# Short and long query tiles in turn in a prompt-attention stage

## What was changed

The units of pairs 0 to 6 come in the order i = 0, 4, 1, 5, 2, 6, 3, 7; pair 7 keeps 0 to 7. VectorE masks first in its step and takes the copies and the reciprocals of the unit before behind it when the tile is short (i < 4 in pairs 0 to 6); otherwise its order is reciprocals, mask, copies (until now copies, reciprocals, mask in every step). The A heads issue all score pieces of a long tile before the turns (two pieces before, two after until now), as the B heads did already. In a step that turns a long A tile, the values of the unit u - 4 stand between its first two and its last two groups. In pairs 0 to 6 each unit's scores wait for the masks of the unit just before. The waits for finished halves of a pair follow the new order.

```diff
--- before.py
+++ after.py
@@ -467,8 +467,20 @@
 
         def unit_at(u):
 
-            pair, i = divmod(u, 8)
+            pair, at_ = divmod(u, 8)
+            i = at_ if pair == 7 else at_ // 2 + 4 * (at_ % 2)
             return pair, pair // 4, i, P * (i + 1)
+
+        def finished_half(u):
+
+            pair, at_ = divmod(u, 8)
+            return {(3 if pair == 7 else 6): (pair, 0), 7: (pair, 1)}.get(at_)
+
+        def values_until(pair, g):
+            return 8 * pair + (8 if g else 4 if pair == 7 else 7)
+
+        def short(step):
+            return step < UNITS - 8 and unit_at(step)[2] < 4
 
         def head_rows(s):
             return slice(64 * s, 64 * s + 64)
@@ -593,19 +605,26 @@
                 k_copy(0, r)
             dve.wait_ge(mask_loaded, 32)
             for step in range(UNITS + OUT_LAG):
-                if 0 <= step - TURN_LAG < UNITS:
-                    gather(step - TURN_LAG)
-                if 0 <= step - 1 < UNITS:
-                    weights(step - 1)
-                if step < UNITS:
+                if short(step):
                     masked(step)
+                    if 0 <= step - TURN_LAG:
+                        gather(step - TURN_LAG)
+                    if step:
+                        weights(step - 1)
+                else:
+                    if 0 <= step - 1 < UNITS:
+                        weights(step - 1)
+                    if step < UNITS:
+                        masked(step)
+                    if 0 <= step - TURN_LAG < UNITS:
+                        gather(step - TURN_LAG)
                 if 0 <= step - 1 < UNITS:
                     combine(step - 1)
                 if step < UNITS and next_round(step) and next_round(step)[1] >= 2:
                     k_copy(*next_round(step))
                 done = step - OUT_LAG
-                if done >= 0 and done % 4 == 3:
-                    low(done // 8, done // 4 % 2)
+                if done >= 0 and finished_half(done):
+                    low(*finished_half(done))
                 if step == UNITS - 1:
                     unit_low(dve, 0, 0, ws[0])
                 if step == UNITS:
@@ -701,7 +720,7 @@
             def out(pair, g):
 
                 mix, j = divmod(pair, 4)
-                act.wait_ge(values_done, 8 * pair + 4 * g + 4)
+                act.wait_ge(values_done, values_until(pair, g))
                 if mix:
                     act.activation(osq[:, j, g * 512:(g + 1) * 512], ps[:, 6 + g], ACT.Square).then_inc(head_squares_ready, 1)
                 dst = ob[:, j, g * 512:(g + 1) * 512] if mix else xn[:, j, 0, g * 512:(g + 1) * 512]
@@ -716,8 +735,8 @@
                 if next_round(step) and next_round(step)[1] < 2:
                     q_copy(*next_round(step))
                 done = step - OUT_LAG
-                if done >= 0 and done % 4 == 3:
-                    out(done // 8, done // 4 % 2)
+                if done >= 0 and finished_half(done):
+                    out(*finished_half(done))
                 if step == 60:
                     act.wait_ge(dec_stored, 2 * DB)
                     act.wait_ge(scores_done, 56)
@@ -768,7 +787,7 @@
                 if i == 0 and pieces[0] == (0, 0):
                     for part in range(2):
                         pe.wait_ge(qk_ready[part], 2 * pair + 2)
-                masked_before = 8 * pair + (0, 0, 1, 2, 4, 5, 6, 7)[i]
+                masked_before = 8 * pair + (0, 0, 1, 2, 4, 5, 6, 7)[i] if pair == 7 else u
                 if masked_before:
                     pe.wait_ge(scores_masked, 2 * masked_before)
                 for c0, s in pieces:
@@ -817,7 +836,7 @@
                 turn_qk(0, r)
             for step in range(UNITS + VALUE_LAG):
                 pieces = score_pieces(step) if step < UNITS else []
-                early = 4 if step < UNITS and unit_at(step)[1] else 2
+                early = 4
                 scores(step, pieces[:early])
                 if step == UNITS:
                     pe.wait_ge(scores_masked, 2 * UNITS)
@@ -829,9 +848,13 @@
                     first = 1 if unit_at(u)[1] else 2
                     turn_p(u, groups[:first])
                     scores(step, pieces[early:])
+                    between = groups[first:] and not unit_at(u)[1] and step >= VALUE_LAG
+                    if between:
+                        values(step - VALUE_LAG)
                     if groups[first:]:
                         turn_p(u, groups[first:])
                 else:
+                    between = False
                     scores(step, pieces[early:])
                 if step < UNITS and next_round(step):
                     turn_qk(*next_round(step))
@@ -841,7 +864,7 @@
                     head_sums(pe, 3)
                 if step >= UNITS + 2:
                     head_broadcast(pe, step - UNITS - 2)
-                if 0 <= step - VALUE_LAG < UNITS:
+                if 0 <= step - VALUE_LAG < UNITS and not between:
                     values(step - VALUE_LAG)
             for w in range(2, 4):
                 head_broadcast(pe, w)
@@ -1053,7 +1076,7 @@
 
             for u in range(UNITS):
                 pair, mix, i, n = unit_at(u)
-                if i == 3:
+                if u % 8 == 3:
                     pool.wait_ge(mask_loaded, 32)
                     move_window(pair)
                 for s in range(1 if mix else 2):
```

## The program it belongs to

```python
def dilated_attn_prompt(q, k, v):                 # mixer A, 8 heads of 64
    qf = q.astype(jnp.float32) * HEAD_DIM ** -0.5
    ...
    res = [dilated_branch_prompt(qf, kf, vf, w, d) for w, d in DIL_PAIRS]
    return combine_branches([r[0] for r in res], [r[1] for r in res])

def diff_attn_prompt(q, k, v, lam):               # mixer B, 4 heads of 2 x 64
    ...
        p1 = jax.nn.softmax(jnp.where(causal, jnp.einsum('bqhd,bkhd->bhqk', qb[..., :HEAD_DIM], k1), NEG), axis=-1)
        p2 = jax.nn.softmax(jnp.where(causal, jnp.einsum('bqhd,bkhd->bhqk', qb[..., HEAD_DIM:], k2), NEG), axis=-1)
        return jnp.einsum('bhqk,bkhd->bqhd', p1 - lam * p2, vf)
```

## Baseline

| | |
|---|---|
| median of three runs | 2561.03 us |
| profiled execution, its own time | 2561.25 us |
| its span in the trace | 2559.3 us |
| TensorE busy over the span | 2466.2 us (96%) |
| VectorE, ScalarE, GpSimd busy over the span | 1060.0, 675.8, 196.9 us |
| TensorE busy, 571 to 604 us (A heads) | 27.46 of 33 us |
| VectorE busy, same stretch | 18.17 of 33 us |
| TensorE busy, 700 to 730 us (B heads) | 26.86 of 30 us |
| VectorE busy, same stretch | 24.13 of 30 us |
| granted clock in both stretches | 1.00 |

### One profiled run, no edit

The page is one execution under the profiler, slowest core; times in us unless marked ns, Lnnn a source line. Parts: engine busy times, 40 slices in busy tenths (PEclk is TensorE's granted clock), DMA queues, the critical chain, the costliest instruction groups (busy, mean ns, idle before and its releaser), DMA issues.

```text
span 2559.3 us, 39454 instructions
## 1 busy us (share of the span) xinstructions
PE 2466.2 (96%) x16305; PEld 2288.8 (89%) x16305; DVE 1060.0 (41%) x2210; ACT 675.8 (26%) x1186; POOL 196.9 (8%) x239
## 2 busy tenths in 40 slices
PE   7999998888889999999999999999999999999998
PEld 6778866655569999999999999999999999999998
DVE  4312056555784533333233333457233333333325
ACT  5221133355664321111111111164201111111112
POOL 0020100044432000000000000040000000000000
PEclk9999999999998999999999999998999999999999
DMA  4321289944562011110111111111111111111101
GB/s 164 111 82 71 113 310 407 367 160 140 181 197 86 9 58 50 50 50 34 34 50 34 50 50 50 35 47 34 50 50 35 49 50 50 50 50 50 34 25 70
DMA packets 119687, 229.42 MB, mean 90 GB/s; under 512 B 6259, under 2 KB 82372, under 8 KB 116971
## 3 DMA queue, kind: packets, MB, share of 16 engines
q1 hardware_dynamic: 113731, 179.60, 20.6%
q0 software_dynamic: 5808, 47.64, 5.4%
HBM read 209.32 MB, written 51.41 MB: 102 GB/s over the span
## 4 chain that ended last, share of the span: by engine, by line
PE 86%; issue 4%; DVE 3%; DMA 3%; SPq 2%; ACT 1%; POOL 1%; DVEq 0%; ACTq 0%
PE ps L1830 74%; PE ps L1864 2%; DMA kraw<-cache_win_k_a 2%; PE ps L793 2%; PE ps L812 2%; PE ps L777 2%; SPq L901 1%; PE ps L1919 1%; DMA wraw<-w_out 1%; PE ps L2147 1%; ACT sm L681 1%; PE ps L1958 1%; POOL sm L1062 1%; DVE pT L576 0%; SPq L904 0%
## 5 line engine op out<-in xcount | busy, mean ns | idle before, releaser
L1830 PE MATMUL ps<-xn,ws 128*128 128x384 f32 (+1 forms) x6744 | 1117.7, 326 | 0.0
L1830 PEld LDWEIGHTS ps<-xn,ws 128*128 128x128 f32 x6744 | 1112.1, 188 | 0.8
L1830 PE MATMUL ps<-hh,ws 128*128 128x384 f32 (+1 forms) x3168 | 530.4, 327 | 0.0
L1830 PEld LDWEIGHTS ps<-hh,ws 128*128 128x128 f32 x3168 | 524.8, 188 | 0.0
L1651 DVE TENSOR_TENSOR act_h<-act_s,ps 128x384 f32<-128x384 f32 x132 | 70.4, 533 | 847.1 <-ACT act_s L1260 847.1
L1260 ACT ACTIVATE act_s<-ps 128x384 f32<-128x384 f32 x132 | 62.7, 475 | 1204.9 <-PE ps L1830 1096.2
L1630 DVE TENSOR_TENSOR x<-ps,x 128x384 f32<-128x384 f32 (+1 forms) x552 | 284.8, 533 | 186.8 <-PE ps L1830 185.1
L1830 PE MATMUL ps<-wp,xn 128*128 128x512 f32 (+1 forms) x1080 | 245.4, 389 | 0.0
L1830 PEld LDWEIGHTS ps<-wp,xn 128*128 128x128 f32 (+1 forms) x1080 | 196.3, 182 | 48.9
L622 DVE TENSOR_TENSOR ws<-wraw,ws 128x2048 fp32r<-128x2048 f32 x63 | 143.9, 2284 | 5.3 <-ACT ws L617 5.3
L1062 POOL TENSOR_TENSOR sm<-sm,pstat 128x128 f32<-128x128 f32 (+7 forms) x96 | 108.8, 1147 | 322.8 <-DVE pstat L554 322.8
(11 more groups left out here) (213 smaller groups left out, 1797.9 us busy)
## 6 DMA issues: line engine op xcount, KB each, us to landing
wraw<-w_gate SPq DMA_DIRECT2D x22, 1024.0 KB, 5.4
wraw<-w_up SPq DMA_DIRECT2D x22, 1024.0 KB, 5.3
wraw<-w_down SPq DMA_DIRECT2D x22, 1024.0 KB, 5.0
kraw<-cache_win_k_a SPq DMA_DIRECT2D x8, 2048.0 KB, 14.6
vraw<-cache_win_v_a SPq DMA_DIRECT2D x8, 2048.0 KB, 11.5
kraw<-cache_k_b SPq DMA_DIRECT2D x64, 256.0 KB, 5.8
vraw<-cache_v_b SPq DMA_DIRECT2D x64, 256.0 KB, 11.2
o_wk_s<-cache_win_k_a POOLq DMA_DIRECT2D x8, 2032.0 KB, 9.4
```

Of the source, the lines that this page charges most:

```text
L1830: r = mm(out, w(a), m(b_), start=(i == 0 and q_ == 0), stop=(i == n - 1 and q_ == 2))
```

## Measured

Change in run time: +0.64%.

The changed kernel takes 2576.85 us (median of six runs, 2572.70 to 2577.63) against 2558.82 us for the kernel before beside it (2557.22 to 2562.01): ratio 1.0064, 95% interval 1.0053 to 1.0074. The profiled execution took 2573.85 us with a span of 2572.0 us; the one before took 2561.25 us with 2559.3 us.

A forecast was written before the change was run, and what follows sets the result against it. It took TensorE, waiting for VectorE's masks, to bound the dilated pairs, and VectorE to be the differential pairs' limit in its adverse case. 2561 us less 22 plus 7 gave about 2546 us, range 2535 to 2559 us.

The forecast's parts named there:

- The gain in the A pairs: First four pairs (dilated heads): about 33 us a pair instead of 38.4, some 22 us won in all.
- earlier masks of long tiles: Dilated pairs: a long step's scores are all issued before the turns, so its mask starts earlier; no size of its own.
- long and short work side by side: Dilated pairs: long score and mask beside a short one, giving each step a more equal mix; no size of its own.
- values between the turned groups: Dilated pairs: values of a short tile fill the gap in which a bank is copied; no size of its own.
- term of 5.5 us a pair: Gain claimed for each of four dilated pairs, from a step-by-step estimate of 33 us against 38.4; some 22 us together.
- The loss in the B pairs: Differential pairs: combination waits for GpSimd's later multiplication, 2 to 3 us a pair, 6 to 9 us over three reordered pairs.
- The strongest way to the other side: Serial score-mask chain leaves dilated pairs 1.5 us gain each, differential pairs lose 5 us each: 2570 us; slower had chance 0.09.

## Looking back

### Why the prediction was wrong

**The main cause.** The change makes VectorE, in the steps of long A tiles, copy the turned groups only after it has masked. There are two banks for turned blocks, and in two long steps of each A pair the turn of the next pair's q and k needs one of them. TensorE takes its work in order and meets that turn ahead of the values, so it stood for 1.6 to 2.6 us, eight times, with the values ready behind it. With seven short ones these waits made 19.7 us, and behind six of the eight the granted clock fell to about half (0.53 and 0.58 in one pair). The four A pairs took 145.50 us before the change and 155.13 us after it. With only the q/k turn moved behind the values they took 136.08 us, 8.42 us less of TensorE's idle time and 10.63 us less of busy time than in the changed kernel, and the kernel took 2559.10 us where the changed one took 2576.85 us. That is the loss in the A pairs and the gain that was to be had there in one. The B pairs' 5.9 us come on top.

**The gain in the A pairs: the step that failed.** The prediction put an A pair at 33 us instead of 38.4 and the four at a gain of 22 us. They lost 9.6 us. It followed the chain of scores, masks and probabilities through each step and did not name the q/k turn, the other user of the two banks: its wait for VectorE's copy stood in the sum as nothing and measured 19.7 us, 19.05 us of the A pairs' time with the clock. Of the three levers that it named (earlier masks of long tiles, long and short work side by side, values between the turned groups), the first worked: mask waits fell, from 31.3 to 16.8 us in the stage and from 4.0 to 0.3 us in an A pair in mid-stage. What the other two are worth no run separates.

The term of 5.5 us a pair, taken four times, was also too large. With the q/k turn behind the values an A pair in mid-stage takes 35.1 us at full clock, 3.3 us less than the 38.4 us at full clock before (its two neighbours, at a clock of 0.96, took 39.8 and 39.9 us). The first pair never took 38.4 us: it took 27.4 us before and 30.7 us with the q/k turn behind the values. Its idle time did not grow (7.26 and 6.99 us); its busy time goes from 20.16 to 23.71 us, by an estimate 1.4 us of it work that moved into the stretch and the rest the clock, 0.89 instead of 1.00. So the four pairs win 9.4 us rather than 22 even with the q/k turn's waits cut from 19.7 to 8.7 us.

**The clock was left out.** Between the kernel before and the changed one TensorE's idle time in the A pairs grew by only 1.4 us, and its busy time by 8.2 us, some 1.4 us of it moved work (an estimate) and the rest the clock, 0.89 instead of 0.98: the idle time had been put together into longer pieces, with a longest wait of 2.6 us in an A pair in mid-stage where it was 1.8 us. A model that adds up waits and durations at one clock could not see that. In the first A pair, which lost 7.5 us, the clock was 0.76 instead of 1.00. The Trainium skill, "TensorE: Matmul & The Clock Gate", section "What's actually happening", says: "the default state is throttled, and activity releases the throttle". The trace agrees with this in one place, where the clock went from 1.00 to 0.53 behind a stretch with 0.53 us of work in 2.50 us, and shows that a single wait does not settle it: behind 0.57 us of work in 3.10 us the clock fell to 0.58 in the third pair and stayed at 1.00 in the fourth.

**The loss in the B pairs: right in its mechanism, and nearly in its size.** It was forecast that the combination would wait for GpSimd at every long tile, 6 to 9 us for three pairs. It was 5.9 us, the waits reached 1.6 us, and with the reciprocals put back ahead of the mask in the short B steps those pairs took 88.33 us together, as before the change.

**The strongest way to the other side.** The prediction named 2570 us, by a serial chain of score and mask that leaves the A pairs 1.5 us each, and by 5 us lost in each B pair. The time came near that by chance, for the way was another: the scores' waits for masks were the ones that fell, and the three B pairs lost 5.9 us together. Undoing only VectorE's order in long A steps gave about 11 us back with the tile order unchanged.

**Why the copy could not pass the mask.** The trace of the changed kernel has a 0.29 us copy standing behind 1.8 us of masks, though its data had been there for 1.7 us. The Trainium skill, "Perfetto Trace Analysis", section "Tensor Engine Instruction (MATMUL, LD_WEIGHTS)", has it so: "ACT/DVE/GPSIMD are strict FIFO" (DVE is VectorE).

What stays open: the medians differ by 18.0 us and the profiled executions by 12.6 us. The mean clock of the profiled execution of the changed kernel is 0.986 and that of its five others 0.985, which fits more stretches at half clock in these but is too coarse to show them. No run puts the q/k turn behind the values and the reciprocals of the B pairs ahead of the mask in one kernel, so whether both gains add is not shown. And why the clock fell behind one wait and not behind another of the same length is open.

### What to carry to other kernels

When one engine's order is changed, look for every other user of the buffers it empties: here a rare piece of work (four q/k turns in eight steps) shared two banks with the stream that was tuned, and stood ahead of ready work. Put an instruction that may wait behind those that need nothing, before reordering the engine that it waits for; this won 18 us where reordering VectorE won 11. Do not multiply by the number of pairs what one pair in mid-stage shows: the first pair got longer where the others got shorter. And look at TensorE's idle time by piece, not only in total: one fall of the clock cost another 1.4 to 1.7 us of busy time here.

### What the hardware showed that was not expected

Behind single waits of 2.14 and 2.55 us in an otherwise busy stream the clock went to the lower of its two levels, 1.2 instead of 2.4 GHz. Whether it falls is not settled by the waits alone. In the changed kernel the third and the fourth A pair have the same waits, but behind the last one, of 2.56 us, the clock stayed up: they took 40.58 us at a clock of 0.92 and 39.02 us at 0.96. Before the change two of three A pairs in mid-stage stood at 0.96 with the same waits as the one at 1.00 (the longest 1.8 us), and took 1.4 and 1.5 us more than it. And with the copies ahead of the mask again in the long steps, two A pairs with the same waits (5.5 us in all, the longest 1.5 us) took 36.46 us at a clock of 1.00 and 38.10 us at 0.96.

```profile
530.71:567.17 36.46, 31.05 (x282) 21.11 (x282) 21.26 (x80) 20.40 (x50) 18.90 (x19) 1.00 0.39 128
567.17:605.27 38.10, 32.71 (x283) 21.69 (x282) 21.36 (x80) 20.41 (x50) 18.91 (x19) 0.96 0.52 165
```

The difference, 1.64 us, is all busy time (31.05 to 32.71 us): that is the price of one fall. The changed kernel's A pairs stand at 0.92, 0.92 and 0.96 in mid-stage, that with the q/k turn behind the values at 1.00 three times, each pair 35.1 us.
